# The last K/V group of an encoder block in quarters, with K and V of a quarter in one transfer unit

### Which function is being tuned?

```python
xn = rms_norm(h, norm_mix_g[l])
proj = xn @ w_in[l]                      # q_a, k_a, v_a, q_b, k_b, v_b
att_a = chunk_band_attention(q_a, k_a, v_a, A_PREV_CHUNKS, bias_a, a_sinks[l])   # 1 chunk back
att_b = chunk_band_attention(q_b, k_b, v_b, B_PREV_CHUNKS,                       # 8 chunks back
                             rel_pos_bias(b_rel_bias[l]), None)
y_a = att_a @ w_branch_a[l]
y_b = att_b @ w_branch_b[l]
gates = jax.nn.sigmoid(xn @ w_gate[l])
merged = gates[..., :D_MODEL] * y_a + gates[..., D_MODEL:] * y_b
h = h + merged @ w_out[l]
hn = rms_norm(h, norm_mlp_g[l])
u = jnp.square(jax.nn.relu(hn @ w_mlp_in[l]))
h = h + u @ w_mlp_out[l]                 # then a final rms_norm
```

### What does the change do?

The four K/V units of the last group held two pieces of `kb` or two of `vb` each; now each holds one `kb` and one `vb` piece of the same quarter of the features. The places of some K/V units and of some attention steps change with it, and the host packs the units piece by piece.

```diff
-KV_ORDER = [(kind, g, u) for g in range(GROUPS - 1) for kind in ("kb", "vb") for u in (0, 2)]
-
-KV_ORDER += [(kind, GROUPS - 1, u) for u in (0, 2) for kind in ("kb", "vb")]
-KV_UNITS = [panel(kind, g, 4)[u:u + 2] for kind, g, u in KV_ORDER]
-
-KV_BEHIND = [0, 0, 5, 10, 12, 18, 20, 25, 31, 36, 38, 42, 46, 50, 54, 60]
+KV_UNITS = [panel(kind, g, 4)[u:u + 2] for g in range(GROUPS - 1) for kind in ("kb", "vb") for u in (0, 2)]
+
+KV_UNITS += [[("kb", GROUPS - 1, u), ("vb", GROUPS - 1, u)] for u in range(4)]
+
+KV_BEHIND = [0, 0, 5, 10, 12, 17, 20, 25, 31, 36, 38, 43, 45, 46, 50, 54]
...
-SQUARE_AT = [2, 6, 7, 8, 13, 14, 15, 15]
+SQUARE_AT = [2, 6, 7, 8, 13, 14, 14, 15]
...
 ANCHORS = ([last_piece("qa", a) for a in range(A_ITEMS)] + [last_piece("qb", 0)] * 2 + [last_piece("vb", 1)] * 2
-           + [last_piece("kb", 2)] * 2 + [last_piece("kb", 3)] * 2)
-SCORES_AT = [at + later for at, later in zip(ANCHORS, [9, 10, 8, 19, 8, 20, 12, 24, 4, 8])]
+           + [last_piece("kb", 2)] * 2 + [CONTEXT_END] * 2)
+SCORES_AT = [at + later for at, later in zip(ANCHORS, [9, 10, 8, 19, 8, 20, 14, 23, 4, 7])]
...
-PROBS_AT = [s + later for s, later in zip(SCORES_AT, [6, 7, 7, 9, 7, 7, 7, 7, 7, 7])]
+PROBS_AT = [s + later for s, later in zip(SCORES_AT, [6, 7, 7, 9, 7, 7, 7, 7, 5, 7])]
...
-VALUES_AT = [s + later for s, later in zip(SCORES_AT, [14, 11, 12, 16, 14, 16, 17, 14, 13, 13])]
+VALUES_AT = [s + later for s, later in zip(SCORES_AT, [14, 11, 12, 16, 14, 16, 16, 14, 13, 12])]
```

More of the change, by code:

```diff
@@ L94 @@
 MIXED = (0, 1)
-WEIGHT_UNITS = [STREAM[1]] + [t for unit, t in enumerate(STREAM[::2]) if t[0] != "x" and unit not in MIXED]
+WEIGHT_UNITS = [[STREAM[1], STREAM[3]]] + [STREAM[2 * unit:2 * unit + 2] for unit in range(UNITS)
+                                           if STREAM[2 * unit][0] != "x" and unit not in MIXED]
 USED = np.cumsum([t[0] != "x" for t in STREAM]).tolist()
@@ L1158, in rows_of @@
     part = w[row0 * P:(row0 + count) * P, columns]
-    return part.reshape(count, P, -1).transpose(1, 0, 2).reshape(P, UNIT)
+    return part.reshape(count, P, -1).transpose(1, 0, 2).reshape(P, PIECE)
 def paired_heads():
@@ L1175, in stream_of @@
                "up": (inputs["w_mlp_in"][0], N4), "down": (inputs["w_mlp_out"][0], N4)}
[L1176 to L1181, removed]
+    units = np.empty((len(WEIGHT_UNITS), P, 2, PIECE), np.float32)
+    for i, unit in enumerate(WEIGHT_UNITS):
+        for h, (kind, n, u) in enumerate(unit):
+            w, columns = sources[kind]
+            blocks = PIECE // columns
+            units[i, :, h] = rows_of(w, u * blocks, blocks, slice(n * columns, (n + 1) * columns))
+    return units.reshape(len(WEIGHT_UNITS), P, UNIT)
 def attention_bias(table, core):
```

### Where does the old version spend its time?

How to read it: one execution, slowest core, us unless ns; L and a number is a source line. 1 busy time by engine, 2 the same in 40 slices (tenths; PEclk the granted TensorE clock), 3 DMA queues, 4 the chain that set the end, 5 groups by cost and what they waited for, 6 DMA issues and landing times.

```text
span 812.3 us, 11344 instructions; the slowest of 8 cores (806.9 to 812.3 us)
## 1 busy us (share of the span) xinstructions
PE 700.6 (86%) x3382; PEld 538.9 (66%) x3382; DVE 648.7 (80%) x712; ACT 551.7 (68%) x684; POOL 14.3 (2%) x24
## 2 busy tenths in 40 slices
PE   6899999999999998977988989997777777777775
PEld 4789888998898897966756666665554454444443
DVE  4988488787866867988998999997777777777775
ACT  5956476676756656576876888887676576665763
POOL 2400000000000000000000000000000000000000
PEclk8999999999999999998998999999999999999998
DMA  8999888799979899999999999999999999999980
GB/s 256 331 329 296 273 250 277 217 272 307 294 224 268 265 309 334 338 338 331 332 340 334 337 336 335 336 335 338 336 337 335 336 337 331 339 339 335 332 278 31
DMA packets 36491, 247.80 MB, mean 305 GB/s; under 512 B 4304, under 2 KB 4944, under 8 KB 7120
## 3 DMA queue, kind: packets, MB, share of 16 engines
q1 hardware_dynamic: 34272, 244.07, 91.4%
q10 hardware_dynamic: 2160, 3.01, 1.3%
HBM read 246.54 MB, written 0.52 MB: 304 GB/s over the span
## 4 chain that ended last, share of the span: by engine, by line
PE 48%; DMA 19%; SPq 15%; ACT 6%; DVE 6%; issue 5%; ACTq 0%; DVEq 0%
SPq L426 14%; PE bank L974 11%; PE bank L976 10%; DMA ring<-weights 9%; PE bank L981 8%; DMA late_ring<-weights 8%; PE bank L983 8%; PE bank L982 8%; ACT w_hi L476 5%; DVE ring_lo L693 2%; DVE late_lo L693 2%; DMA ring<-context 2%; PE bank L1070 2%; PE bank L1097 0%; DVE v_parts L748 0%
## 5 line engine op out<-in xcount | busy, mean ns | idle before, releaser
L693 DVE TENSOR_TENSOR ring_lo<-ring,w_hi 128x1024 fp32r<-128x1024 f32 x307 | 364.7, 1222 | 92.3 <-ACT w_hi L476 91.1
L476 ACT ACTIVATE w_hi<-ring 128x1024 fp32r<-128x1024 f32 x307 | 308.0, 1051 | 79.3 <-PE bank L983 41.0
L693 DVE TENSOR_TENSOR late_lo<-late_ring,w_hi 128x1024 fp32r<-128x1024 f32 x148 | 175.9, 1221 | 34.9 <-ACT w_hi L476 34.3
L476 ACT ACTIVATE w_hi<-late_ring 128x1024 fp32r<-128x1024 f32 x148 | 149.2, 1050 | 49.3 <-DMA late_ring<-weights 37.2
L974 PE MATMUL bank<-w_hi,att 128*128 128x512 f32 x320 | 135.6, 424 | 27.8 <-DVE late_lo L693 11.8
L974 PE MATMUL bank<-w_hi,x_st 128*128 128x512 f32 x256 | 104.4, 408 | 11.3 <-DVE late_lo L693 9.5
L974 PEld LDWEIGHTS bank<-w_hi,att 128*128 128x128 f32 x320 | 61.6, 192 | 67.4 <-issue 56.6
L976 PE MATMUL bank<-ring_lo,x_st 128*128 128x512 f32 x204 | 79.9, 392 | 0.0
L981 PE MATMUL bank<-w_hi,xn 128*128 128x256 f32 (+1 forms) x272 | 78.9, 290 | 0.0
L983 PE MATMUL bank<-w_hi,xn 128*128 128x256 f32 (+1 forms) x272 | 78.7, 289 | 0.0
L976 PE MATMUL bank<-ring_lo,att 128*128 128x512 f32 x180 | 71.6, 398 | 0.0
(11 more groups left out here) (186 smaller groups left out, 904.6 us busy)
## 6 DMA issues: line engine op xcount, KB each, us to landing
ring<-weights SPq DMA_DIRECT2D x152, 1024.0 KB, 15.6
late_ring<-weights SPq DMA_DIRECT2D x74, 1024.0 KB, 32.6
ring<-context SPq DMA_DIRECT2D x3, 1024.0 KB, 13.4
bias<-att_bias ACTq DMA_DIRECT2D x10, 256.0 KB, 9.7
ring<-weights SPq DMA_DIRECT2D x4, 512.0 KB, 19.3
ring<-context SPq DMA_DIRECT2D x2, 512.0 KB, 8.2
late_rest<-own SPq DMA_DIRECT2D x1, 512.0 KB, 10.6
out<-scaled SPq DMA_DIRECT2D x2, 128.0 KB, 2.3
```

What stands on the lines that cost most here:

```text
L476: nc.scalar.activation(hi_piece(j), src, ACT.Copy).then_inc(piece_hi, 1)
L693: nc.vector.tensor_tensor(lo_piece(j), raw, hi_piece(j).bitcast(F32), ALU.subtract)\
```

### What were the times without the change?

| what | before |
|---|---|
| time, median of 3 runs (lowest to highest) | 809.03 us (808.97 to 812.2) |
| time of the profiled execution | 813.81 us |
| span of its slowest core (all cores) | 812.3 us (806.9 to 812.3) |
| TensorE busy | 700.6 us, 86% |
| VectorE busy | 648.7 us, 80% |
| ScalarE busy | 551.7 us, 68% |
| moved by DMA | 247.80 MB, mean 305 GB/s |

### What was expected?

TensorE sets the pace to about 290 us, then the weight stream at 336 GB/s; 1.3 us lost at the dry spot against 2.0 us from faster flow wins about 0.7 of 809.0 us: 808.3 us, between 803.5 and 812.5.

### Did it help?

Change in run time: +0.68%.

The kernel after is slower: its time is 1.0068 times that of before, with a 95% interval from 1.0056 to 1.0079, from 16 executions of each. On 809.0 us that is 5.5 us, so about 814.5 us. Executions in which cores of a die ran at a lower clock, and such cores in a profiled execution (6 and 7 in that of after), are left out throughout. The traces are read on core 4, which spans 810.6 us before and 809.5 us after. The time is that of the slowest core and a core's own span moves by several microseconds from one execution to the next, so the spans of single cores decide nothing; the flow of the stream does.

What follows compares the result with a forecast made beforehand.

Steps and rivals of the forecast that it cites:

- Where the end is set: End of the kernel: set by when the weight stream last runs dry, near 276.3 us, plus the bytes then left.
- The places in the dense K/V work: Last K/V group: its first unit, behind 45 own units instead of 46, runs 263.5 to 274.5 us; 1.3 us lost.
- the late ring: Late weight slots, first refilled at 291.8 us before: they open 17 us earlier, three slots open at once.
- faster flow between 280 and 300 us: Weight stream after the dry spot: reaches 336 GB/s sooner, instead of 290 and 315, winning back 0.67 MB, 2.0 us.
- The step that failed: End of the context work: some 25 us earlier, but where TensorE waits for data anyway, so nothing was counted for it.
- The way to slower: Units 45 and 46 nearly back to back: value-bank wait and second dry spot near 287 us, some 3 us each; chance 0.17.

### Why was the prediction wrong?

The prediction was 808.3 us, practically no change, within 803.5 to 812.5; measured was a ratio of 1.0068, some 814.5 us. The main cause: the last K/V group (the weights that are multiplied with all 512 context tokens) ends six own units (those multiplied with the core's 64 tokens alone) earlier, and that leaves about 10 us of VectorE's work undone while TensorE is busy with K/V (54.2 us of work from 260 to 340 us, 64.2 before). Behind the end of the context work VectorE then sets the pace. The slots, the SBUF places of the 1 MB units, come free about 7 us late (the same unit is issued at 386.7 us instead of 380.0), and the stream of weights runs dry between 380 and 395 us (the hole). From 370 to 410 us it moves 1.28 MB less than before on core 4, 3.8 us at 336 GB/s, and it does not get them back, since the transfers set most of the rest of the time (the DMA share is 1.00 from 410 to 780 us). With VectorE's split of the ba and bb pieces, the weights of the two attention branches, halved (32 pieces, 28 of them behind the context end), the stream kept 334 GB/s in that stretch and the ratio fell to 1.0014, with an interval from 0.9998 to 1.0029; with ScalarE's halved instead the stream had 288 GB/s and the ratio was 1.0053.

- *Where the end is set.* "When the stream last runs dry, plus the bytes then left" was the right frame: the loss is one later dry spot. But the prediction placed the last one at 276 us and did not look for another behind it.
- *The places in the dense K/V work.* It said that the first unit of the group would run from 263.5 us (it began at 263.52), that the late ring would open 17 us earlier (275.9 instead of 292.7 us on core 4), and that the stream would be a little worse off at this dry spot, by 1.3 us, against a gain of 2.0 us from faster flow between 280 and 300 us. The gain was not seen: on the same core these two stretches had 306 GB/s each, and 320 and 308 before. On this core neither term mattered in the end: by 370 us both kernels had moved the same, 287 GB/s over the whole.
- *The step that failed.* "The context ends some 25 us earlier, but that falls where TensorE waits for data anyway." It ended 18 us earlier (the last matmul on the context begins at 328.4 us, 346.3 before), and TensorE did not wait for data there. It waited for VectorE: from 340 to 382 us no transfer stands in the chain of waits of either kernel, and all of TensorE's waits on core 4, 9.3 us before and 9.5 after, are for VectorE. After the change the low parts are 28.4% of the chain, and VectorE is busy for 28.3 of the 30 us from 340 to 370 us (26.6 before). TensorE's waits name mostly the attention and gate steps that VectorE does between the splits; with the split lighter on VectorE, those for `att` and `probs` from 340 to 410 us fall from 3.1 and 1.7 to 1.2 and 0.6 us, and with ScalarE's they stay at 3.1 and 1.7. A DMA share of 1.00 was read as a stream that no longer waits; it said only that issued transfers were still running. In the kernel before, the issuing queue itself waited for free slots in 94.5 us of the 110 from 300 to 410 us (73.9 on own matmuls, 20.6 on K/V matmuls), and in only 12.4 of the 200 from 500 to 700 us. So its slots were already close to full, and the later use of the pieces showed as a hole.
- *The way to slower.* The prediction gave a chance of 0.17 to a time over 0.5% longer, and its strongest way there was two K/V units back to back, with TensorE waiting for the value banks and a second dry spot near 287 us: 814 us. That is near the time measured, but by luck, as the way was another: TensorE was not idle between 270 and 310 us, and on core 4 the stream had recovered by 370 us.

Why VectorE: to make the low part of a piece takes it 1.22 us (128x1024, subtract), ScalarE 1.05 us for the high part, and a transfer of a piece 1.56 us (half of a 1.05 MB unit at 336 GB/s). VectorE has the attention steps and the finished results to do beside it, so it has almost no reserve to catch up with. The Trainium skill, "VectorE: DVE Perf Modes", in its section on the TRN2 errata, gives (N+151)/0.96 ns for a float32 addition of two tensors; for a subtraction of 1024 elements that makes an estimate of 1224 ns. The trace agrees, with 1221 and 1222 ns.

That the places and not the quarters do this is shown by two runs. In the kernel before, one K/V unit moved from behind 60 to behind 55 own units brought the hole (282 to 322 GB/s from 370 to 410 us on four cores, 329 to 337 before); its one time, 814.1 us, does not stand clear of the 809.7 to 814.1 us of before. The new places with the old halves showed the hole too, with 296 to 304 GB/s on all eight cores, and took 814.7 and 817.4 us in two executions.

What stays open: the hole accounts for 3.8 us on core 4 and, against the same core before, for 3.0 to 4.9 us on cores 0 to 5 (1.0 to 1.6 MB), of about 5.5 us. Cores 0 and 3 were behind by 370 us already, with 283 GB/s over the whole where they had 287 and 289; a core with 283 also occurs with VectorE's part lighter, where the ratio was 1.0014, so that is not shown to come from the change. VectorE's lighter split was not timed in the kernel before, so how much of its gain lies outside the hole is not shown.

### What carries over to other kernels?

Work that hides beneath a stage bound by one engine is not free to move: when the stage is shortened, ask which engine did its own work beneath it, and whether it has the reserve to do that later. A DMA share of 1.00 does not say that transfers set the pace (here the issuing queue waited for slots in 94.5 of 110 us beside it); look at what the issuing queue waits for and at what the consumers wait for, and count how full the slots are. A pause in the release of slots costs nothing while issued transfers last over it, and here it showed when it came 7 us later.

### What did the hardware show that was not expected?

The rate of a transfer-bound stretch differed between profiled executions by as much as the effect on one core. From 500 to 700 us all eight cores of before streamed at 336 or 337 GB/s, those of after at 338 to 341; the kernel before with the lighter split had 337 to 340 too, so the change is not needed for it, and no run says what sets it. Core 4 ended 1.1 us earlier after than before although it had lost 1.28 MB: 339 instead of 336 GB/s from 410 to 780 us is worth some 3.3 us, by estimate. So a stall on one core has to be judged by the slowest core over many executions.

The Trainium skill, "HBM Reference", section "Specifications (TRN2)", says that the two cores of a memory domain share its bandwidth, about 358 GB/s for each. The 336 to 341 GB/s of all cores of all runs from 500 to 700 us are within that; no run here had one core of a pair streaming alone.
